# A hybrid Fourier and retention layer on 8 cores: mixing products over four PSUM banks, output-stage transposes two rows to a pair of banks, and VectorE's part of the gate row two slots behind TensorE's

## The edit

The diff does four things. The mixing products G take four banks (0 to 3) in the second sequence and for the last group of the first, where they took banks 0 and 1 in turn. The copies E of the mixing stage's edge column go from ScalarE to VectorE. In the output stage the transposes of two rows fill one pair of banks (4 and 5, or 6 and 7 for the next two rows). EV follows every second row, behind YN, and all its eight pieces (now 128x256) are VectorE's, where six pieces of 128x512 were VectorE's and two ScalarE's every fourth row. VectorE's part of the gate row (now GG) moves from slot (2, 10) to slot (2, 12), behind the other work of that slot; TensorE's GT stays where it was.

```diff
--- before.py
+++ after.py
@@ -564,11 +564,12 @@
 
         def G(g, n):
             q.wait_ge(("Y", b, g, 3), ("YE", b), ("AB", 3))
-            q.wait_ge(bank.take(n % 2, "G", b, g, n))
+            z = ps[g_bank(b, g, n)][:, :]
+            q.wait_ge(bank.take(g_bank(b, g, n), "G", b, g, n))
             q0, mir = 8 * (G_PARTS[n] % 2), G_PARTS[n] // 2
-            e.matmul(ps[n % 2][:, :], M.ABm[:, g, 0, :], M.Yt[g][:, 0, q0:q0 + 8, mir:mir + 64],
+            e.matmul(z, M.ABm[:, g, 0, :], M.Yt[g][:, 0, q0:q0 + 8, mir:mir + 64],
                      start=True, stop=False)
-            e.matmul(ps[n % 2][:, :], M.ABm[:, g, 1 + mir, :], M.Yt[g][:, 1, q0:q0 + 8, mir:mir + 64],
+            e.matmul(z, M.ABm[:, g, 1 + mir, :], M.Yt[g][:, 1, q0:q0 + 8, mir:mir + 64],
                      start=False, stop=True).then_inc(s.up("Gp", b, g, n), 1)
 
         fourier_order(b, fgate=lambda k: fgate(b, k, 2 + k % 2), E=E, S2=S2, G=G)
@@ -653,7 +654,7 @@
 
         def P(h, t):
             if b:
-                q.wait_ge(("hT", t // 4, 5), ("hTa", t // 4, 7), ("cen", 1 if h >= 2 else 0, h))
+                q.wait_ge(("hT", t // 2, 7), ("cen", 1 if h >= 2 else 0, h))
             else:
                 q.wait_ge(("h0", GROUP_OF_X[t // 4], 1), ("h1", GROUP_OF_X[t // 4], 7))
                 q.wait_ge(("cen", 0, h) if h or t else ("cena",))
@@ -745,9 +746,10 @@
         def XT(t):
             q.wait_ge(("xn", t))
             for ic in range(8):
-                if t % 4 == 0 and ic % 2 == 0:
-                    q.wait_ge(bank.take(4 + ic // 2, "hTa" if ic + 1 in NEXT_ON_ACT else "hT", t // 4, ic + 1))
-                ins = e.transpose(out=psb[4 + ic // 2][:, ic % 2 * 512 + t % 4 * 128:ic % 2 * 512 + t % 4 * 128 + 128],
+                k, c0 = 4 + t // 2 % 2 * 2 + ic // 4, ic % 4 * 256 + t % 2 * 128
+                if t % 2 == 0 and ic % 4 == 0:
+                    q.wait_ge(bank.take(k, "hT", t // 2, ic + 3))
+                ins = e.transpose(out=psb[k][:, c0:c0 + 128],
                                   in_=M.xn[t % 2][:, ic * 128:(ic + 1) * 128], identity=M.ident)
             ins.then_inc(s.up("xT1", t), 1)
 
@@ -891,8 +893,8 @@
                 do("FG", GATES[b, n, i])
             if b == 0 and (n, i) == (1, 14):
                 do("AB")
-            if b == 0 and (n, i) == (2, 10):
-                do("GT")
+            if b == 0 and n == 2 and i in (10, 12):
+                do("GT" if i == 10 else "GG")
 
 
 
@@ -903,6 +905,11 @@
 
 
 G_PARTS = (0, 3, 1, 2)
+
+
+def g_bank(b, g, n):
+
+    return n if b or g == 3 else n % 2
 
 
 def fourier_order(b, **parts):
@@ -925,7 +932,6 @@
             do("G", g, n)
 
 
-NEXT_ON_ACT = (6, 7)
 
 
 def out_order(b, **parts):
@@ -944,9 +950,9 @@
         if b == 0:
             do("XT", t)
             do("ORS", t)
-            if t % 4 == 3:
-                do("EV", t // 4)
             do("YN", t)
+            if t % 2:
+                do("EV", t // 2)
             if t + 2 < NT:
                 do("SQ", t + 2)
                 do("SC", t + 2)
@@ -970,12 +976,6 @@
         act(M.mixT[:, k // 4, k % 4 * 512:(k % 4 + 1) * 512], ps[pg][:, :], ACTF.Silu).then_inc(s.up("sf", b, k), 1)
 
     def fourier(b):
-        def E():
-            q.wait_ge(("Ep", b))
-            for g in range(4):
-                act(M.Yt[g][:, :, :, 64], ps[0][:, g * 32:(g + 1) * 32].rearrange("p (s q) -> p s q", s=2),
-                    ACTF.Copy).then_inc(s.up("YE", b) if g == 3 else s.up("YE_", b, g), 1)
-
         def S2(g):
             for kq in range(4):
                 q.wait_ge(("S2", b, g, kq))
@@ -984,7 +984,7 @@
                     ps[4 + kq].rearrange("p (k a j) -> p a k j", k=4, a=32), ACTF.Copy).then_inc(
                         s.up("Y", b, g, kq), 1)
 
-        fourier_order(b, fgate=lambda k: fgate(b, k, 2 + k % 2), E=E, S2=S2)
+        fourier_order(b, fgate=lambda k: fgate(b, k, 2 + k % 2), S2=S2)
 
     def retention(b):
         def TAB():
@@ -1128,13 +1128,7 @@
             q.wait_ge(("ssq1", t), ("rs1", t - 4) if t >= 4 else None)
             act(M.sd[t // 2 % 2][:, one], M.ssq[t // 2 % 2][:, one], ACTF.Sqrt, bias=M.eps).then_inc(s.up("sd1", t), 1)
 
-        def EV(g):
-            q.wait_ge(("xT1", 4 * g + 3))
-            for ic in NEXT_ON_ACT:
-                act(M.hT[:, ic, g * 512:(g + 1) * 512], psb[4 + ic // 2][:, ic % 2 * 512:ic % 2 * 512 + 512], ACTF.Identity,
-                    scale=M.aT[:, ic, 1:2], bias=M.shT[:, ic, 1:2]).then_inc(s.up("hTa", g, ic), 1)
-
-        out_order(b, OUT=OUT, ORS=ORS, SQ=SQ, EV=EV)
+        out_order(b, OUT=OUT, ORS=ORS, SQ=SQ)
 
     q.wait_ge(("small",))
     act(M.siluT, M.cT, ACTF.Silu).then_inc(s.up("siluT"), 1)
@@ -1172,7 +1166,7 @@
         def G(g, n):
             q.wait_ge(("Gp", b, g, n), ("sf", b, g * 4 + 3))
             toks = M.mixT[:, g, :].rearrange("p (q j) -> p q j", q=16)
-            lp, z = G_PARTS[n], ps[n % 2].rearrange("p (q j) -> p q j", q=8)
+            lp, z = G_PARTS[n], ps[g_bank(b, g, n)].rearrange("p (q j) -> p q j", q=8)
             if lp < 2:
                 o = toks[:, 8 * lp:8 * lp + 8, 0:64]
             else:
@@ -1180,7 +1174,13 @@
                 z = z[:, ::-1, ::-1]
             tt(o, z, o, ALU.mult).then_inc(s.up("G", b, g, n), 1)
 
-        fourier_order(b, G=G)
+        def E():
+            q.wait_ge(("Ep", b))
+            for g in range(4):
+                ts(M.Yt[g][:, :, :, 64], ps[0][:, g * 32:(g + 1) * 32].rearrange("p (s q) -> p s q", s=2), 1.0, None,
+                   ALU.mult).then_inc(s.up("YE", b) if g == 3 else s.up("YE_", b, g), 1)
+
+        fourier_order(b, E=E, G=G)
 
     def retention(b):
         def TAB():
@@ -1254,7 +1254,7 @@
                     ins = tt(M.ck[:, bb, sd, :, :], k, decay, ALU.mult)
             ins.then_inc(s.up("ck", h), 1)
 
-        def GT():
+        def GG():
             q.wait_ge(("gvec", 1))
             for half in range(2):
                 q.wait_ge(("ggp", half))
@@ -1332,7 +1332,7 @@
             stt(o, psb[RING[b, "OTp", h, p]][:, 0:512], M.gn[:, h:h + 1], o, ALU.mult, ALU.mult).then_inc(
                 s.up("OT", b, h, p), 1)
 
-        retention_order(b, CEN=CEN, CENB=CENB, CENTRE0=CENTRE0, SCL=SCL, ADA=ADA, EV=EV, CK=CK, GT=GT, TAB=TAB, F=F, R=R, QD=QD, ST=ST, PT=PT, N=N, OT=OT)
+        retention_order(b, CEN=CEN, CENB=CENB, CENTRE0=CENTRE0, SCL=SCL, ADA=ADA, EV=EV, CK=CK, GG=GG, TAB=TAB, F=F, R=R, QD=QD, ST=ST, PT=PT, N=N, OT=OT)
 
     def out(b):
         def SC(t):
@@ -1345,9 +1345,9 @@
             ts(M.xn[t % 2], M.xb[t % 5], root, None, ALU.mult).then_inc(s.up("xn", t), 1)
 
         def EV(g):
-            q.wait_ge(("xT1", 4 * g + 3))
-            for ic in [k for k in range(8) if k not in NEXT_ON_ACT]:
-                ts(M.hT[:, ic, g * 512:(g + 1) * 512], psb[4 + ic // 2][:, ic % 2 * 512:ic % 2 * 512 + 512],
+            q.wait_ge(("xT1", 2 * g + 1))
+            for ic in range(8):
+                ts(M.hT[:, ic, g * 256:(g + 1) * 256], psb[4 + g % 2 * 2 + ic // 4][:, ic % 4 * 256:ic % 4 * 256 + 256],
                    M.aT[:, ic, 1:2], M.shT[:, ic, 1:2], ALU.mult, ALU.add).then_inc(s.up("hT", g, ic), 1)
 
         def ORS(k):
```

## What the kernel has to compute

```python
h_c = modulate(rms_norm(ctx, g_pre), shift_c, scale_c)          # context, only its retention states are used
...
h = modulate(rms_norm(x, g_pre), shift, scale)                  # x: (16, 2048, 1024) f32
f_in, f_gate, q, k, v, r_gate = jnp.split(h @ w_in, IN_SPLITS, axis=-1)
q = axial_rotary(split_heads(q), row, col) * QK_SCALE
k = axial_rotary(split_heads(k), row, col)
ret, _, _ = bidirectional_retention(q, k, split_heads(v), decay_logit, st_fwd, st_bwd)
# fourier_branch: real part of fft2 over tokens and the 128 channels of a group,
# times w_fourier of the group, times silu(f_gate)
y = jnp.concatenate([fourier_branch(f_in, f_gate, w_fourier),
                     gated_retention(ret, r_gate, ret_gn_gain)], axis=-1) @ w_out
x_next = x + gate * rms_norm(y, g_post)
```

## Baseline

| | before |
|---|---|
| time, median of 3 runs | 697.53 us (697.42 to 697.65) |
| the profiled execution's own time | 698.03 us |
| its span, slowest core (core 1) | 696.5 us |
| spans of the eight cores | 689.6 to 696.5 us |
| mean granted TensorE clock of a core | 0.981 to 0.989 |
| PE (TensorE matmul) busy | 599.0 us, 86% |
| DVE (VectorE) busy | 402.0 us, 58% |
| ACT (ScalarE) busy | 362.9 us, 52% |
| POOL (GpSimd) busy | 166.8 us, 24% |

### Its profile

One profiled execution on the slowest core, in us unless ns is written; L12 is line 12 of the kernel. 1 busy time (PEld: TensorE's weight loads), 2 busy tenths in 40 slices (PEclk: granted clock), 3 DMA queues, 4 the chain that ended last, 5 costly groups with the idle time before them and its releaser, 6 DMA issues.

```text
span 696.5 us, 13851 instructions; the slowest of 8 cores (689.6 to 696.5 us)
## 1 busy us (share of the span) xinstructions
PE 599.0 (86%) x4272; PEld 357.0 (51%) x4272; DVE 402.0 (58%) x780; ACT 362.9 (52%) x876; POOL 166.8 (24%) x401
## 2 busy tenths in 40 slices
PE   0317768898989999989999999999999999989994
PEld 0304445665745756645444445565665656543441
DVE  3034557777657674413466655668676763433776
ACT  5106843565535565454577655566464755452332
POOL 4002222533323334400011121142433425200000
PEclk9999979999989999999999999999999999999998
DMA  8999259997044522870199999000400005740993
GB/s 190 169 247 295 71 64 144 173 182 93 1 56 67 122 62 47 163 196 20 62 199 210 186 149 134 1 1 2 123 1 1 2 1 92 147 127 1 297 302 156
DMA packets 30659, 79.38 MB, mean 114 GB/s; under 512 B 3318, under 2 KB 13814, under 8 KB 30460
## 3 DMA queue, kind: packets, MB, share of 16 engines
q0 software_dynamic: 15488, 28.88, 28.6%
q1 hardware_dynamic: 15100, 49.62, 25.4%
HBM read 77.99 MB, written 25.17 MB: 148 GB/s over the span
## 4 chain that ended last, share of the span: by engine, by line
PE 70%; DVE 10%; DMA 8%; issue 5%; ACT 4%; POOL 2%; DVEq 0%; ACTq 0%; POOLq 0%
PE ps L665 17%; PE ps L741 15%; PE ps L541 8%; PE ps L645 8%; DMA R<-w_in 6%; PE ps L673 6%; DVE R L1155 4%; ACT R L966 4%; DVE R L1163 4%; PE ps L597 2%; PE ps L683 2%; DMA R<-c_sin 2%; PE ps L693 2%; PE ps L712 1%; PE ps L560 1%
## 5 line engine op out<-in xcount | busy, mean ns | idle before, releaser
L966 ACT ACTIVATE R<-ps 128x128 bf16<-128x128 f32 (+5 forms) x494 | 247.6, 538 | 281.6 <-PE ps L665 107.5
L665 PE MATMUL ps<-R 128*128 128x384 bf16 x1024 | 188.4, 332 | 16.5 <-DVE R L1155 11.8
L665 PEld LDWEIGHTS ps<-R 128*128 128x128 bf16 x1024 | 98.0, 99 | 79.6 <-issue 24.6
L1155 DVE TENSOR_TENSOR R<-R 128x1024 bf16<-128x1024 bf16 (+3 forms) x187 | 115.7, 655 | 20.2 <-ACT R L966 11.6
L1155 DVE TENSOR_TENSOR R<-ps,R 128x512 bf16<-128x512 f32 (+2 forms) x114 | 72.2, 650 | 86.0 <-PE ps L571 46.7
L741 PE MATMUL ps<-R 128*128 128x512 bf16 x512 | 113.3, 379 | 2.6 <-DVE R L1163 2.2
L1163 DVE SCALAR_TENSOR_TENSOR R<-R,ps 128x128 f32<-128x128 f32 x240 | 83.0, 346 | 56.0 <-PE ps L693 26.0
L498 POOL CAST R<-R 128x128 bf16<-128x128 f32 x240 | 72.7, 307 | 158.6 <-DVE R L1163 158.4
L966 ACT ACTIVATE R<-R 128x512 bf16<-128x512 bf16 (+7 forms) x162 | 96.1, 631 | 12.7 <-DMA R<-x 6.5
L741 PEld LDWEIGHTS ps<-R 128*128 128x128 bf16 x512 | 49.3, 98 | 60.3 <-issue 4.0
L1163 DVE SCALAR_TENSOR_TENSOR R<-ps,R 128x512 bf16<-128x512 bf16 (+1 forms) x64 | 64.9, 1014 | 9.8 <-PE ps L722 6.6
(11 more groups left out here) (73 smaller groups left out, 501.3 us busy)
## 6 DMA issues: line engine op xcount, KB each, us to landing
R<-x SPq DMA_DIRECT2D x48, 512.0 KB, 8.7
out<-R POOLq DMA_DIRECT2D x16, 512.0 KB, 11.4
out<-R SPq DMA_DIRECT2D x16, 512.0 KB, 5.3
R<-w_in POOLq DMA_DIRECT2D x5, 1024.0 KB, 17.6
R<-w_ada POOLq DMA_DIRECT2D x8, 512.0 KB, 23.5
R<-R SPq DMA_DIRECT2D x64, 64.0 KB
R<-w_out POOLq DMA_DIRECT2D x16, 256.0 KB, 6.8
R<-ctx SPq DMA_DIRECT2D x4, 512.0 KB, 18.6
```

What stands on the lines that cost most here:

```text
L665: ins = e.matmul(ps[k][:, 0:384], M.hT[:, ic, t * 128:(t + 1) * 128], W(ic, 1024 + h * 512, 1408 + h * 512), start=ic == 0, stop=ic == 7)
L966: return e.activation(out=out, in_=in_, func=func, **kw)
L1155: return e.tensor_tensor(out=out, in0=in0, in1=in1, op=op)
```

## A guess before measuring

TensorE was taken to bound all three changed places, each idle time adding to the end. Gains of 3.1 + 2.4 + 4.5 + 3.5 = 13.5 us gave 684.0, set to 684.5 us for absorption, range 681 to 690.

## On the chip

Change in run time: -1.7%.

The changed kernel takes 685.5 us (median of 4 runs, 684.95 to 686.91), beside 697.59 us (697.42 to 698.47) for the kernel before. The ratio is 0.9827 with a 95% interval of 0.981 to 0.9844, so it is faster by 12.1 us. The profiled execution took 684.95 us; its slowest core, core 5, spans 683.4 us, where the slowest before, core 1, spanned 696.5.

The account below looks back on a forecast made before the run.

Parts of the forecast that it names:

- reserve: Whole kernel: allowance for absorption by waits that lie behind, moving the forecast from 684.0 to 684.5 us.
- The wait at the gate row: Gate row: with VectorE's part moved, state updates run first, so TensorE's whole 3.11 us wait goes; taken as 3.1.
- The lower clock behind that wait: Projection matmuls behind the gate row: the clock's fall goes with the idle time before it; 2.4 us.
- The mixing stage: Mixing: four banks should hide waits of 3.3 us for G banks and 1.8 for ScalarE behind E; 4.5 of 5.1.
- The output stage: Output stage: waits for XT banks (1.9 us) and YN (2.2) go, less 0.6 for VectorE's eight pieces; 3.5 net.
- The rival: Output stage: 128x256 pieces cost nearly 128x512 time, TensorE loses about 1.5 us per pair; about 699 us, chance slower 0.03.

## Afterwards

### Why the prediction was right in sum, and which step was not

The forecast was 684.5 us and the kernel took 685.5, within the range of 681 to 690. That it came so near is in part luck, since a term that was too large met one that was too small and a reserve. Main cause of the gain: three groups of TensorE's waits for VectorE and ScalarE went away. Each part was run alone on the kernel before: the gate row's VectorE part moved two slots back gave 3.2 us, the four banks and E on VectorE 5.1 us, the output stage 3.6 us. Their sum is 11.9 us, and all together gave 12.1. Each of these differences is known to about 1.2 us, and within that the parts simply add.

- **The wait at the gate row, taken as 3.1 us: right.** VectorE stood 2.12 us for TensorE's gate row and then spent four operations of 0.68 us on it, all ahead of the state updates that free the next bank. With the move alone the kernel took 693.8 us in place of 697.04, and the 3.11 us wait in front of the transposes was gone.
- **The lower clock behind that wait, taken as 2.4 us more: wrong, the step that failed.** The forecast read the fall of the clock (from 2.4 to 1.2 GHz, 2.77 us for eight matmuls that take 1.46) as the consequence of this one wait and counted all of it as gain. With the move alone the time fell by 3.2 us, the wait and nothing more. On six of the eight cores, the slowest among them, the fall came 12 us later, behind the next wait of 2.04 us, where eight matmuls took 3.12 us in place of 1.89. In the changed kernel's profile only core 5 had it there, and that core is the slowest, 683.4 us, where the other seven span 680.5 to 681.5. Those seven did gain the clock: their stretch from the gate row to the first edge product E was 108.1 us, core 5's was 109.8. The metric saw nothing of it. The price was mis-sized as well. Before, that stretch was 111.1 to 111.2 us on the three cores without a fall and 112.3 to 113.0 on the five with one, so a fall costs 1.2 to 1.9 us in it and not 2.4. On the slowest core, core 1, it made TensorE 2.9 us later at the next transposes, but TensorE then waited 0.72 us for VectorE there in place of the 1.75 on cores without a fall, which left 1.9.
- **The mixing stage, taken as 4.5 us: right in mechanism, too small.** Alone it gave 5.1 us, by the starts 1.2 in the first sequence and 4.1 in the second. The forecast added up listed idle time. Matmuls of 512 columns are drawn 0.38 us long and start every 0.22, so up to 0.17 us of each late start is hidden under the predecessor's bar, and a start that is only that late is in no list. In the second sequence the waits fell by 2.7 us and the stage by 4.1. Of this the four banks gave 3.5 and the move of the edge copies E to VectorE 0.6. The margin was thinner than forecast: with four banks TensorE took 0.66 us for a mixing product with its share of the stage-two products S2 and not 0.69, beside VectorE's 0.65, and where no S2 was left at the end of the stage one wait of 0.6 us remained. The Trainium skill, page "Perfetto Trace Analysis", section "Optimizing Tensor Performance", says that independent matmul groups should rotate through different PSUM banks so that the evacuation of one overlaps the next. The traces agree: with two banks the products of this stage waited 3.3 us in all, with four 0.5.
- **The output stage, taken as 4.1 us of waits less 0.6 for VectorE's new load: near in sum by two errors that work against each other.** The stretch of the fifteen rows shrank by 4.3 us, from 64.4 to 60.1. The waits were worth more than their list: with two of VectorE's eight pieces for two rows left out the stage took 58.9 us, 5.5 less than before. The load cost more than thought, at least 1.2 us (60.1 less 58.9) and not 0.6. The forecast took a piece of half the width at half the time or less, about 0.26 us in sequence. Eight took 2.63 us, 0.33 each, where a full-width one took 0.47 (2.81 us for six). Half the width saves only 0.14 us; from the two widths an estimate of the part that does not shrink is 0.19 us. Yet VectorE's work for two rows was about 7.5 us in all, close to the 7.6 of the forecast, since the rest of it was shorter than taken. So what was mis-sized is what a VectorE that is nearly as busy as TensorE, at 7.8 us for two rows, costs TensorE. The Trainium skill, page "Perfetto Trace Analysis", section "Optimizing Scalar/DVE Operations", gives VectorE a data-access overhead per instruction of about 125 ns on PSUM. That is of the same kind and smaller than the 0.19 us estimated from the two widths here; the measurement decides.
- **The rival, 699 us if half-width pieces cost the full-width time of 0.47 us: did not come.** A piece took 0.33 us, and VectorE still kept 6.3 us of idle time ahead of its reciprocals in the stage, down from 19.3.
- **The whole.** 3.1 + 2.4 + 4.5 + 3.5 was 13.5 us, less 0.5 for absorption, which made 13.0. Measured: 3.2 + 0 + 5.1 + 3.6 = 11.9 for the parts and 12.1 for the whole. The reserve of 0.5 us and the 0.6 more from the mixing stage covered about half of the 2.4 us of clock that the slowest core did not get.

The order of VectorE's work, the scaling of an output row (YN) ahead of the emptying of the transposes' banks (EV), was not itself the gain in the output stage. With only that order changed the kernel took 699.6 us, 2.6 slower than the 697.04 beside it: the transposes then waited 5.3 us for four banks that EV was just emptying. The order pays only with the rest of the change in this stage, the pairs of banks and the emptying after every two rows. What those give without the order was not run.

What stays open is why the clock falls on some cores and not on others behind the same wait, and how often in the long run. Behind the wait of 2.03 or 2.04 us the profiled runs show it on one core of eight for the changed kernel, on six with the gate row alone moved, and on four for the changed kernel with two pieces of EV left out. No run takes that wait away, so whether the clock would then stay up is not shown.

### What to carry to other kernels

When matmuls overlap, size a bank wait from start to start and not from the list of idle time: here 2.7 us of listed waits were 4.1 us of stage. Count a wait's own length as the gain of removing it, and leave the slower clock behind it out of the sum when another wait follows, as the one of 2.04 us did here 12 us later. Before an engine gets the same data in twice as many pieces, take the fixed part of a piece (0.19 us of 0.33 here) into its load, and see that the engine whose queue frees a bank does not stand for a result that nobody needs yet.

### What the runs showed of the hardware

Idle time of TensorE of 2.04 us, after some 10 us of almost unbroken work, was followed by the lower clock on six of eight cores of one run, and on cores 1 and 2 of the same run the same 2.04 us was not. In the kernel before, 3.11 us of idle time was followed by it on five cores and not on the three others. On core 0 the eight matmuls of 512 columns behind the fall started 0.37 us apart on the mean (210.01 to 212.96) in place of 0.22. The fall makes a small part of the spread of the cores' spans. Before, core 3 kept the full clock and spanned 689.6 us, core 1 did not and spanned 696.5. Of these 6.9 us they had 5.1 when they came to the gate row, and 1.7 arose between it and E.

VectorE reading bf16 from PSUM with scale and shift took 0.33 us in sequence for 128x256 and 0.47 us for 128x512, which is 0.14 us for 256 more columns, on top of an estimated 0.19 us that does not shrink.
